# A bias table spread over 128 rows by copies from memory to memory, and VectorE's weight differences and block turns of an RWKV-7 stage moved to other steps

### Which function is being tuned?

```python
u = _rmsnorm(x, lw['g_attn'])
zA, zq, zk, zv, ziq, zik, ziw, zmq, zg = _split(u @ lw['w_in'], IN_SIZES)
o_a, new_shift, new_wkv = _rwkv7_time_mix(zA, shift0, wkv0, lw)
...
    # sparse attention: a bias by distance, from a table of 32 buckets x 8 heads
    bias = rel_bias[_t5_bucket(idx - ps[None, :, None])].astype(jnp.float32)
    logits = jnp.where(sel_ok[:, :, None, None, :], logits + bias, -jnp.inf)
...
    # RWKV-7, 16 heads of 64: one step per token
    sa = jnp.einsum('bhvk,bhk->bhv', S, a)
    S = S * w[:, :, None, :] + sa[..., None] * b[:, :, None, :] + v[..., None] * k[:, :, None, :]
    y = jnp.einsum('bhvk,bhk->bhv', S, r)
    # then a group norm over each head
    mean = jnp.mean(y, axis=-1, keepdims=True)
    var = jnp.mean(jnp.square(y - mean), axis=-1, keepdims=True)
...
gates = jax.nn.sigmoid(zg).reshape(B, T, N_BRANCH, D_MODEL)
mixed = (gates[:, :, 0] * (o_a @ lw['p_a']) + gates[:, :, 1] * (o_b @ lw['p_b'])
         + gates[:, :, 2] * (o_m @ lw['p_m']))
h = x + mixed @ lw['w_o']
h = h + _hier_moe(_rmsnorm(h, lw['g_ffn']), lw)
```

### Which lines change?

The bias rows now go once to memory (8 x 640 values), and four copies from memory to memory, each of 32 rows per head, make the 128 rows. In the Strassen scheme the second of the two weight differences that followed p1 is now made at the p3 step, ahead of the wait for p3. The block turn of `kh` moves from level 1 to level 2 of the recurrence. The block turn of the final state moves from before the mean to after the squared deviations, and it now splits the two merge steps there.

```diff
+        dram_brow = nc.dram_tensor("bias_row", (H_B, BW), F32, kind="Internal").ap()
...
-        SUMS = {"p1": ("t13",), "p3": ("t2",), "p2": ("c11", "t4"), "p6": ("u2",), "p7": ("u3",), "p5": ("c22", "c12"), "p4": ("c21",)}
+        SUMS = {"p1": (), "p3": ("t13", "t2"), "p2": ("c11", "t4"), "p6": ("u2",), "p7": ("u3",), "p5": ("c22", "c12"), "p4": ("c21",)}
...
-            pload(dram_bias, brow[0:H_B, :].unsqueeze(1).to_broadcast([H_B, P, BW]), "brow_out")
+            pload(dram_brow, brow[0:H_B, :], "brow_out")
             pool.wait_ge(s("brow_out"), 16)
+            for x in range(0, P, 32):
+                pload(dram_bias[:, x:x + 32, :], dram_brow.unsqueeze(1).to_broadcast([H_B, 32, BW]), "brow_out")
+            pool.wait_ge(s("brow_out"), 80)
...
-            def weights_13(g):
+            def weights_1(g):
 
                 b11, b12, b21, b22 = operands(g)
                 dve.wait_ge(*made(g, "p1"))
                 V.tensor_tensor(b11, b12, b11, ALU.subtract)
+                dr()
+
+            def weights_32(g):
+
+                b11, b12, b21, b22 = operands(g)
                 V.tensor_tensor(b12, b22, b12, ALU.subtract).then_inc(s("pair_sums"), 1)
-                dr()
-
-            def weights_2(g):
-
-                b11, b12, b21, b22 = operands(g)
                 dve.wait_ge(*made(g, "p3"))
+                dr()
                 V.tensor_tensor(b22, b22, b11, ALU.subtract).then_inc(s("pair_sums"), 1)
                 dr()
...
                     if l == 0:
                         turn(tokm[:, NCH:2 * NCH, :], chunks_of(bh))
-                    elif l == 1:
+                    elif l == 2:
                         turn(tokm[:, 2 * NCH:3 * NCH, :], chunks_of(kh))
...
                 dve.sem_inc(s("rw_fin"), 1)
                 merged(1)
+                dve.wait_ge(s("rw_mean"), j + 1)
+                V.scalar_tensor_tensor(yy, bank[2][:, 0:T], -1.0 / HD_A, yy, ALU.mult, ALU.add)
+
+                V.scalar_tensor_tensor(kk, zt(Z_R), pv("rwkv_r_k"), k2, ALU.mult, ALU.mult)
+                dr()
+                V.tensor_tensor(t1, yy, yy, ALU.mult)
+                dr()
+                dve.sem_inc(s("rw_dev"), 1)
+                merged(1)
                 dve.wait_ge(s("so_free"), primed(j))
                 turn(SOb, SF)
                 dr()
                 dve.sem_inc(s("rw_so"), 1)
-                dve.wait_ge(s("rw_mean"), j + 1)
-                V.scalar_tensor_tensor(yy, bank[2][:, 0:T], -1.0 / HD_A, yy, ALU.mult, ALU.add)
-
-                V.scalar_tensor_tensor(kk, zt(Z_R), pv("rwkv_r_k"), k2, ALU.mult, ALU.mult)
-                dr()
-                V.tensor_tensor(t1, yy, yy, ALU.mult)
-                dr()
-                dve.sem_inc(s("rw_dev"), 1)
-                merged(2)
+                merged(1)
                 dve.wait_ge(s("rw_std"), j + 1)
```

More of the change, by code:

```diff
@@ L1842, in weights_13 @@
                 V.tensor_tensor(b11, b12, b11, ALU.subtract)
+                dr()
+            def weights_32(g):
+                b11, b12, b21, b22 = operands(g)
                 V.tensor_tensor(b12, b22, b12, ALU.subtract).then_inc(s("pair_sums"), 1)
+                dve.wait_ge(*made(g, "p3"))
                 dr()
-            def weights_2(g):
-                b11, b12, b21, b22 = operands(g)
-                dve.wait_ge(*made(g, "p3"))
                 V.tensor_tensor(b22, b22, b11, ALU.subtract).then_inc(s("pair_sums"), 1)
@@ L1894, in pair_part @@
                 if name == "p1":
-                    weights_13(g)
+                    weights_1(g)
                 elif name == "p3":
-                    weights_2(g)
+                    weights_32(g)
                 elif name == "p2":
@@ L2230, in _ @@
                 merged(1)
-                dve.wait_ge(s("so_free"), primed(j))
-                turn(SOb, SF)
-                dr()
-                dve.sem_inc(s("rw_so"), 1)
                 dve.wait_ge(s("rw_mean"), j + 1)
@@ L2242, in _ @@
                 dve.sem_inc(s("rw_dev"), 1)
-                merged(2)
+                merged(1)
+                dve.wait_ge(s("so_free"), primed(j))
+                turn(SOb, SF)
+                dr()
+                dve.sem_inc(s("rw_so"), 1)
+                merged(1)
                 dve.wait_ge(s("rw_std"), j + 1)
```

### What does the profiler show before the change?

How to read it: one execution, slowest core, us unless ns; L and a number is a source line. 1 busy time by engine, 2 the same in 40 slices (tenths; PEclk the granted TensorE clock), 3 DMA queues, 4 the chain that set the end, 5 groups by cost and what they waited for, 6 DMA issues and landing times.

```text
span 2077.3 us, 32158 instructions
## 1 busy us (share of the span) xinstructions
PE 1944.9 (94%) x13437; PEld 1456.2 (70%) x13437; DVE 925.0 (45%) x2146; ACT 277.7 (13%) x699; POOL 64.8 (3%) x119
## 2 busy tenths in 40 slices
PE   8969999999999999999999999999996999889996
PEld 6648988999988888888788887877773333333332
DVE  3046433666555666666766657621003222121212
ACT  2222011111212010110111101100011000000002
POOL 0010000000001000000000000000000000000000
PEclk9989999999999999999999999999997999999999
DMA  8563443534323232332424233267434999999997
GB/s 282 88 182 122 154 144 122 163 122 162 124 89 122 83 121 89 101 112 83 126 84 125 87 105 102 91 233 255 153 132 150 428 426 427 428 428 427 428 422 275
DMA packets 196723, 404.80 MB, mean 195 GB/s; under 512 B 11648, under 2 KB 166112, under 8 KB 181472
## 3 DMA queue, kind: packets, MB, share of 16 engines
q1 hardware_dynamic: 187616, 379.50, 50.3%
q0 software_dynamic: 6304, 19.14, 3.4%
q10 hardware_dynamic: 2656, 4.06, 0.6%
HBM read 392.01 MB, written 10.67 MB: 194 GB/s over the span
## 4 chain that ended last, share of the span: by engine, by line
PE 75%; DMA 9%; DVE 8%; DVEq 3%; issue 3%; SPq 1%; ACT 1%; ACTq 0%
PE bank L898 26%; PE bank L1110 6%; PE bank L1243 6%; PE bank L1330 6%; PE bank L868 5%; PE bank L1363 3%; DMA Z<-in_w 3%; PE bank L845 3%; PE bank L1210 3%; DMA SC<-in_w 3%; PE bank L1380 2%; DMA ring<-in_w 2%; PE bank L1313 2%; DVEq L1844 1%; DVE ring L1850 1%
## 5 line engine op out<-in xcount | busy, mean ns | idle before, releaser
L898 PE MATMUL bank<-uT,ring 128*128 128x144 f32 x3008 | 408.9, 290 | 0.0
L898 PEld LDWEIGHTS bank<-uT,ring 128*128 128x128 f32 x3008 | 382.1, 191 | 8.1 <-issue 0.4
L898 PE MATMUL bank<-ring 128*128 128x144 f32 x2256 | 315.9, 294 | 14.1 <-DVE ring L1850 13.2
L898 PEld LDWEIGHTS bank<-ring 128*128 128x128 f32 x2256 | 292.9, 194 | 24.6 <-DVE ring L1850 19.1
L868 PE MATMUL bank<-ring,Z 128*128 128x256 f32 x512 | 120.8, 391 | 19.4 <-issue 19.4
L1110 PE MATMUL bank<-Z,ring 128*128 128x288 f32 x512 | 130.6, 411 | 0.0
L1243 PE MATMUL bank<-SC,ring 128*128 128x288 f32 x512 | 128.4, 409 | 1.1 <-DVEq L360 1.1
L868 PEld LDWEIGHTS bank<-ring,Z 128*128 128x128 f32 x512 | 96.7, 193 | 40.9 <-issue 28.1
L1243 PEld LDWEIGHTS bank<-SC,ring 128*128 128x128 f32 x512 | 96.0, 190 | 29.6 <-DVEq L360 1.6
L1110 PEld LDWEIGHTS bank<-Z,ring 128*128 128x128 f32 x512 | 95.3, 190 | 29.4 <-issue 4.5
L1330 PE MATMUL bank<-ring,Z 128*64 128x512 f32 x352 | 105.3, 628 | 8.3 <-issue 8.3
(11 more groups left out here) (438 smaller groups left out, 2336.0 us busy)
## 6 DMA issues: line engine op xcount, KB each, us to landing
ring<-in_w_in SPq DMA_DIRECT2D x102, 1024.0 KB, 7.7
ring<-in_w SPq DMA_DIRECT2D x40, 2048.0 KB, 31.1
Z<-in_w SPq DMA_DIRECT2D x31, 2048.0 KB, 30.0
SC<-in_w SPq DMA_DIRECT2D x21, 2048.0 KB, 29.1
ring<-in_w_mem_kv SPq DMA_DIRECT2D x16, 1024.0 KB, 9.3
ring<-in_w_o SPq DMA_DIRECT2D x16, 1024.0 KB, 8.0
ring<-in_p_b SPq DMA_DIRECT2D x8, 1024.0 KB, 5.7
ring<-in_p_m SPq DMA_DIRECT2D x8, 1024.0 KB, 8.6
```

What stands on the lines that cost most here:

```text
L898: ins = mm(b[:, 0:HALF], w[:, c, :], m[:, c, :], start=c == 0, stop=c == 7)
```

### How long did it take before?

| | |
|---|---|
| median of 3 runs | 2077.15 us (2075.08 to 2079.55) |
| profiled execution, its own time | 2079.27 us |
| its span | 2077.3 us |
| TensorE (PE) matmul busy | 1944.9 us, 94% |
| VectorE (DVE) busy | 925.0 us, 45% |
| chain of work that ended last | PE 75%, DMA 9%, DVE 8%, DVE sequencer 3%, issue 3% |
| 58 to 70 us: data moved, share of the DMA engines' time | 102 GB/s, 0.69 |
| 105 to 110 us: the same; PE busy; granted clock | 60 GB/s, 0.50; 0; 0.50 |
| landing of the one bias write of 2560 KB | 54.1 us |
| 16 matmuls of line 868 from 118.32 us, and from 283.04 us | 6.25 us, and 3.65 us |
| 1610 to 2020 us: data moved | 422 to 428 GB/s |

### What was expected?

TensorE was taken to bound every stage before the experts, so its gaps count. Savings of 22.0 + 9.8 + 11.9 + 3 less 4 gave 42.7 us, rounded to 42, for 2035 us, between 2023 and 2049.

### Faster or slower?

Run time went down by 1.4%.

The changed kernel took 2046.93 us (median of 4 runs, 2044.28 to 2053.2) against 2076.11 us before. The ratio is 0.9862, with a 95% interval of 0.9836 to 0.9888, a gain of 29.2 us. The profiled execution was the longest of the four, 2053.2 us with a span of 2051.4 us, so the last few microseconds of the two traces are not compared.

The account below looks back on a forecast made before the run.

Parts of the forecast that it names:

- the moved weight difference: RWKV blocks: lightens the stretch ahead of the level update, t2 waits fall 3 us; in the attention heads t2 comes later, 4 us.
- the experts simply start earlier: Experts after the blocks: start earlier by the whole sum won, since nothing before them is bound by memory.
- the wait for the level update: Eight RWKV blocks: TensorE's wait of 1.22 us a block falls as differences after p1 and kh turn get lighter, 9.8 us.
- the wait for the squared deviations: Eight RWKV blocks: of a 1.82 us wait, the 1.49 us of the state turn ahead of it goes, 11.9 us.
- gap and slow matmuls: Before the first matmul on a memory strip: 19.4 us gap and 2.6 us of slow matmuls go, 22.0 us.
- t2 in the blocks: Eight RWKV blocks: TensorE's waits for t2, 0.7 us a block, fall by about half, 3 us.
- t2 ahead of the blocks: Attention heads, where p1 and p3 fall in different steps: t2 comes one difference later, a cost of 4 us.
- The forecast's strongest rival: Copies saturate DMA as strips are due, gap stays, t2 stalls 23 early pairs by 1.2 us: 2083 us; chance of slower 0.02.

### Why was the prediction right, and where a step failed?

The forecast was 2035 us, between 2023 and 2049, and faster; the kernel took 2046.93 against 2076.11 us. The direction held, and the range with 2 us to spare. The sum was too large, 42.7 us where 29.2 came, and most of the difference is one step: the moved weight difference was counted as 3 us of help in the blocks and cost 7.8 us there.

**Main cause of the gain: a bias write that held up a weight strip.** The forecast took the 19.4 us for which TensorE stood before its first memory strip, and 2.6 us of slow matmuls behind it, for the effect of the bias write from 8 partitions. With that part of the change alone the kernel took 2057.55 us, 19.7 us less than before (14 to 22 us by the interval), against 22.0 forecast. That is two thirds of the measured gain of 29.2 us. Half of the strip landed 43.9 us after its issue before and at most 10.2 us after. From the start of the first RWKV block to the mean in the last one, the lead was 20.8 us and unchanged, and at the end of the spans it was 21.1 us (2077.3 against 2056.2): the forecast that the experts simply start earlier by what is won ahead of them was right too.

**Why that write was slow.** The forecast only said that copies from memory are not tied to 8 partitions. With the same four pieces written from the 8 partitions the kernel took 2069.0 us and the gap of TensorE was back at 16.6 us, although all 16 DMA engines were occupied (0.98 of their time, at 54 GB/s). A packet of 5,120 bytes took 776 ns in one write and 1453 ns in four pieces, but 196 ns from memory. So the reading of those few partitions was the limit, and it slowed the write and held the engines that the weights needed. The Trainium skill (SBUF — State Buffer, section "Door 1: The DMA port swizzle") says that four neighbouring partitions share one of 16 ports of about 27.2 GB/s, so 8 partitions reach two of them. That makes an estimate of 54.4 GB/s and 48 us for the 2.62 MB; the trace agrees, with a landing after 54.1 us and 51 GB/s moved in stretches where the write ran alone. The Trainium skill (DMA: Bandwidth & Descriptors, section "Why a DMA increments its semaphore by 16 and not by 1") says that a transfer is spread over the largest number of engines up to 16 that divides the outermost sizes of both its sides, here 8; the trace agrees, with a share of the engines of about 0.5 for the one write.

**The two turns.** The forecast said that the wait for the level update, 1.22 us a block, would go, and that the wait for the squared deviations would lose the 1.49 us of the state turn: 9.8 + 11.9 = 21.7 us. In the traces the first fell from 9.8 to 2.2 us over eight blocks and the second from 14.7 to 2.7 us, together 19.6 us. With the bias copies and the turns but both weight differences made together behind p1, the kernel took 2031.52 us, 26.0 us less than with the bias copies alone. There the two waits fell by 18.8 us and the t2 waits in the blocks from 5.0 to 0.8 us: the help for t2 that the forecast wanted came from the turns alone. The whole gain of that kernel was 45.8 us, more than the 42.7 of the forecast.

**The step that failed: the moved weight difference.** The forecast counted it as help, since it lightened the stretch ahead of the level update, and let the waits for t2 (the sum that product p6 needs) fall by 3 us in the blocks. They rose there from 5.0 to 12.8 us. The difference that left p1's step did not leave VectorE's path; it came to stand right ahead of t2, 1.2 us of work, with t2 as the next thing that TensorE needs. And once the turn of kh (one of the two block turns) had moved to the next level, the old place had room: VectorE stood idle there for 1.05 us until the level's matmuls ended. The cost ahead of the blocks was forecast well, 4 us against 12.4 - 8.3 = 4.1. Putting that one difference back made the kernel 15.4 us faster (2031.52 against 2046.93 us). The waits of TensorE say the same: the t2 waits fell by 4.1 us ahead of the blocks and by 12.0 us inside them, and the other two waits changed by less than a microsecond together. The moved difference with the turns left in place lost too: 2065.26 us, against 2057.55 with the bias copies alone.

**A term that the forecast did not have: the clock in the blocks.** TensorE's busy time in the eight blocks was 645.1 us before and 644.9 us with the bias copies alone, with three short stretches at a granted clock of 0.50. In the four kernels with turns or difference moved it was 639.8 to 640.1 us, at a clock of 1.00. These 5 us are no part of any wait. Without them the time would have come out near 2052 us (an estimate: 2046.93 + 5.0), outside the range, so that the range held is in part luck. They do not touch the 15.4 us, since both kernels of that comparison have them.

| term | forecast, us | by the runs, us |
|---|---|---|
| gap and slow matmuls | -22.0 | -19.7 (time, alone) |
| level update | -9.8 | -7.6 (waits) |
| squared deviations | -11.9 | -12.0 (waits) |
| t2 in the blocks | -3 | +7.8 (waits) |
| t2 ahead of the blocks | +4 | +4.1 (waits) |
| clock in the blocks | none | -5.0 (busy time) |
| clock after the attention | none | +5.0 (profiled executions) |
| sum | -42.7 | -27.4, against -29.2 measured |

The last term is worked out from the mean clock of the two windows named under what stays open: 25 x (0.86 - 0.66) = 5.0 us.

**The forecast's strongest rival** had the copies fill the DMA engines just when the strips were due, with all 23 early pairs losing 1.2 us each. The copies were done by 75 us, 24 us before TensorE came to the strip, and ten t2 waits stood ahead of the blocks, most of which had been there before.

**What stays open.** The profiled executions also differ in a stretch after the attention, where the clock is at its lower level for a while: the window of 25 us that holds it has a mean of 0.86 before (621 to 646 us) and 0.66 after (605 to 630 us). It was also longer in the profile of the kernel with the difference put back, and as short as before with the bias copies alone: the first RWKV block starts at 649.0 us in the one and 643.6 us in the other, although the work up to there is in the same order in both and its waits are the same. So this term may belong to the execution and not to the change, and the medians need not carry it. No run shows what decides it, nor why the stretches of lower clock are gone from the blocks. Why one half of the late strip landed after 10.2 us and the other after 43.9 us, beside the same write, is open too.

### What carries over to other kernels?

A wait that a change removes must be followed to the next thing that the bound engine asks for: work moved past one deadline counts fully against the next one, and it pays only if the new place has idle time. Two moves that aim at the same wait should be priced one after the other; here, moving the turn alone had made nearly all the room, and moving the difference as well cost 15.4 us. A transfer that reads a few partitions over and over is to be judged by what it keeps from others: this one was awaited by nothing urgent and still stopped TensorE for 19.4 us.

### What did the runs show of the hardware?

- The replicated write from 8 partitions ran at about 51 GB/s however many DMA engines worked on it; with 8 on it a packet of 5,120 bytes took 776 ns at the median, with all 16 on it 1453 ns, and the two halves of the weight strip behind it landed after 38.5 to 41.1 us.
- The same bytes copied from memory to memory took 196 ns a packet, and each of the four copies of 640 KB landed 7.9 us after its issue (median).
- This stall of TensorE cost more than its length: behind the gap of 19.4 us the clock stood at 0.50 and the first 16 matmuls took 6.25 us, against 3.62 us with no gap ahead of them.
- With the same matmuls in the eight blocks, TensorE was busy for 645.1 us in the kernel before and 640.1 us in the changed one, at a mean granted clock of 0.99 and 1.00. In the six profiled executions this went with VectorE's order: the two kernels with the old order had the longer time, the four with a changed order the shorter one.
